# First attention's scores as three products over 64 rows each, and an earlier split of the next unit's first weight chunks

## The chip, the cores and the metric

The kernel runs on the 8 cores of one Trainium2 chip, every core with the same program and its own slice of the rows. The metric is the device time in microseconds of the slowest core. In the tables and rows below, PE is TensorE (the matrix engine), PEld its weight loads, DVE VectorE, ACT ScalarE, POOL GpSimd and SP the engine that issues the transfers. A difference of less than about 0.5% in the time of this kernel can't be told from none.

## The reference

A trunk of two layers over 1024 positions of width 1024. Layer 0 is a causal differential attention of 8 heads. Each head has two sub-heads of 64 numbers; queries and keys are normed per sub-head, and a head's weights are the softmax of the first sub-head less lambda times the softmax of the second:

```python
s = jnp.einsum('bqhd,bkhd->bhqk', qi, k) * scale - sub_slopes * dist
p = jax.nn.softmax(where(dist >= 0, s, -inf)).reshape(bsz, A_HEADS, 2, Q_BLOCK, seq)
a = p[:, :, 0] - lam * p[:, :, 1]
o = rms_norm(einsum('bhqk,bkhe->bqhe', a, v), a_subln_g) * (1 - lambda_init) * silu(z)
h = h + gate * (o @ a_w_out)
```

From h, one shared set of keys and values is made, and layer 1 is an attention over a window of 128 positions with 16 query heads that read it. Shift, scale and gate of every sub-layer come from a product of the conditioning vector with large weight matrices ("ada" below), whose sums are formed on VectorE.

## The kernel before

**Numbers in two halves.** TensorE takes a rounded form of float32 (fp32r) at a quicker pace than float32. To keep the precision, most operands are kept as a rounded high half and the remainder, the low half, and a product is the sum of high x high, high x low and low x high (`three`, L611 to L615).

**Units and chunks.** The first attention is worked off in units, one head each (u = 0 to 7). In unit u, TensorE projects 1024 rows, in eight tiles (`project`), with that head's weights, which come as eight chunks of 128 x 512, numbers 8u to 8u + 7. A chunk is loaded by SP into one of four `raw` buffers (`load_w`), ScalarE writes its high half (`split_high`, L1012) into one of 11 places of a ring, and VectorE or GpSimd writes its low half (`split_low`, L436). A load into a `raw` buffer waits for the low half of the chunk four before it. Even chunks of the next unit are split by GpSimd, the odd ones by VectorE.

**One head behind.** While TensorE projects head u, it also does the attention of head h = u - 1: four visits `scores(h, t, c)`, for two tiles of queries (t) and two halves of the keys (c), then the turning of the weights (`turn_weights`, L677) and their product with the values (`weigh`, L686). VectorE takes the masked maximum of each score tile (L1534), ScalarE the exponentials (L1064), VectorE combines the two sub-heads (L1551).

**The scores before.** The keys' buffer `kk[:, s, :]` holds, for sub-head s, the high half in 64 rows and the low half in the other 64. For this the low half is written to the other 64 rows than those it was read from, in two operations of 64 rows (L1510, L1511), and so is the high half (L1056, L1057). The queries stand twice: `qd` holds each sub-head's 64 numbers two times side by side, four tiles are turned (`turn_queries`, L641), and high and low half of the queries have all 128 rows. A visit is then two products of 128 rows for each sub-head, four in all (L667, L668), and has all four combinations of halves in it.

**The order** is written out by hand, engine by engine; semaphores hold the engines together. At the border of two units, TensorE does `scores(h, 0, 0)`, projects tile 0 of the new unit with all eight chunks (each chunk waited for by its low half), and then turns the second half of the keys (`turn_keys`, L652), for which VectorE has to have normed them (`group_sums`, `group_norm`, L1482 to L1499). VectorE also has one sum of "ada" (`later_modulation`, L1452) between most of its other steps.

**The end of the first attention.** After unit 7, TensorE multiplies the heads' outputs with the out weights (`out_a`, chunks 64 to 79; the chunks from 72 on are loaded in pairs into `raw_out`), and between these does the scores of head 7. `turn_last_out` (L701), `gate_as_rows` (L808), `turn_rows` (L860) are its steps there that depend on VectorE and ScalarE. In the second attention, `b_scores` (L931) multiplies with 64 rows at a time: the products for key head 0 use rows 0 to 63, those for key head 1 rows 64 to 127.

Of the kernel before, what the change touches and what calls it, by code (L numbers as in the profile page):

```python
# [88 lines left out]
def flat(t):  # L89
    return t.rearrange("p a n -> p (a n)")  # L90
# [17 lines left out]
def build(nc, x_rows, par, par_rows, dist_a, dist_b, ada_w, w_all, w_b, w_kv, out):  # L108
    ctx = ExitStack()
    with ctx:  # L110
# [44 lines left out]
        qd = sb("qd", [P, 4, 2, HD])  # L155
# [286 lines left out]
        def _(sp):  # L442
# [64 lines left out]
            for u in range(1, A_HEADS):  # L507
                k = 8 * (u + 1)
                for c in range(4):
                    load_w(k + c)  # L510
                if u == 1:

                    load_w(k + 4)
                    load_w(k + 5)
                    load_w(k + 6)
                    for i in range(2):
                        load_ada(2, i)
                else:
# [4 lines left out]
                    load_w(k + 5)  # L523
                    if u + 1 < A_HEADS:
                        load_ada(u + 1, 0)
                    load_w(k + 6)
# [25 lines left out]
        def _(pool):  # L552
# [29 lines left out]
            for u in range(1, A_HEADS):  # L582
                gate_clamp(u)
                gate_silu(u)
                if u == 1:

                    pool.wait_ge(w_low[0], KD + 1)
                    split_low(pool, 2 * KD + 2)
                else:
                    halve(u)  # L590

                    pool.wait_ge(w_low[0], 4 * (u + 1))
                    for k in range(8 * (u + 1), 8 * (u + 2), 2):
                        split_low(pool, k)
# [14 lines left out]
        def _(pe):  # L609
# [227 lines left out]
            out_a(0, 1, range(5, 6))  # L837
# [4 lines left out]
            out_a(0, 1, range(6, h))  # L842
# [4 lines left out]
            out_a(1, 1, range(0, 4))  # L847
# [41 lines left out]
            out_a(1, 1, range(4, h))  # L889
# [27 lines left out]
            project_gates(0, 0)  # L917
# [4 lines left out]
            mm.then_inc(b_turned, 1)  # L922
            S_BANK = (4, 6)
# [84 lines left out]
        def _(act):  # L1008
# [37 lines left out]
            def queries_high(h):  # L1046
                act.wait_ge(q_turned, h + 1)

                at_least(act, scored, 4 * h)
                act.activation(qst[:, 0, :, :], groups(ps[:, B_KQ, :], P), ACT.Identity, scale=gqk[:, 0:1]).then_inc(q_high, 1)  # L1050
# [181 lines left out]
            for u in range(2, A_HEADS):  # L1232
# [8 lines left out]
                out_high(h - 1)  # L1241
                exps(h, 0)
                copy_out(u, 1)
                copy_out(u, 2)
# [6 lines left out]
                roots(2 * u)  # L1251
                copy_out(u, 4)
                weights_out(h, 1)
                split_high(k + 8)
# [3 lines left out]
                split_high(k + 9)  # L1258
                out_roots(h)
                split_high(k + 10)  # L1260
# [10 lines left out]
            for j in range(8, 10):  # L1271
                split_high(k + j)
            keys_high(2 * h + 1)
            split_high(k + 10)
            out_high(h - 1)
# [163 lines left out]
        def _(dve):  # L1439
# [46 lines left out]
            def group_norm(g):  # L1486
# [4 lines left out]
                if g % 2 == 0:  # L1491

                    at_least(dve, q_turned, h)
                    dve.tensor_tensor(qd[:, :, :, :], groups(flat(st[:, Q0:Q0 + 2, :]), HD).unsqueeze(2).to_broadcast([P, 4, 2, HD]),
                                      rs[:, 0:4].unsqueeze(2).unsqueeze(3).to_broadcast([P, 4, 2, HD]),
                                      ALU.mult).then_inc(q_normed, 1)
                    first = 4
# [3 lines left out]
            def queries_low(h):  # L1501
                dve.wait_ge(q_high, h + 1)
                dve.scalar_tensor_tensor(out=flat(qst[:, 1, :, :]), in0=ps[:, B_KQ, :], scalar=gqk[:, 0:1],
                                         in1=flat(qst[:, 0, :, :]).bitcast(F32), op0=ALU.mult, op1=ALU.subtract).then_inc(q_split, 1)

            def keys_low(g):
# [3 lines left out]
                dve.tensor_tensor(kk[HD:P, 0, c], ps[0:HD, B_KQ, :], kk[0:HD, 0, c].bitcast(F32), ALU.subtract)  # L1510
                dve.tensor_tensor(kk[0:HD, 1, c], ps[HD:P, B_KQ, :], kk[HD:P, 1, c].bitcast(F32), ALU.subtract).then_inc(k_split, 1)  # L1511
# [188 lines left out]
            for u in range(2, A_HEADS):  # L1700
# [3 lines left out]
                if u > 2:  # L1704
                    split_low(dve, k + 5)
                    group_sums(2 * h + 1)
                    split_low(dve, k + 7)
# [10 lines left out]
                masked_max(h, 1, 0, 1)  # L1718
                later_modulation(u, 3)
                for s in range(2):  # L1720
                    masked_max(h, 1, 1, s)
                later_modulation(u, 4)
# [3 lines left out]
                group_norm(2 * u)  # L1726
                later_modulation(u, 6)
                queries_low(u)
                split_low(dve, k + 9)
# [4 lines left out]
                later_modulation(u, 7)  # L1734
# [4 lines left out]
            split_low(dve, k + 5)  # L1739
# [6 lines left out]
            keys_low(2 * h + 1)  # L1746
            split_low(dve, k + 9)
            out_low(h - 1)
# [175 lines left out]
            dve.tensor_copy(gcol[:, :, :], mod[:, M_B_GATE:M_B_GATE + KD].unsqueeze(2).to_broadcast([P, KD, P])).then_inc(gate_cols, 1)  # L1924
# [4 lines left out]
            b_sink_logits(0)  # L1929
            b_masked_max(2)  # L1930
# [97 lines left out]
```

## Time and profile before

| | |
|---|---|
| median of 3 runs | 457.62 us (456.47 to 458.34) |
| the profiled execution | 457.1 us |
| its span, slowest core (core 0) | 454.1 us |
| spans of the 8 cores | 449.0 to 454.1 us |
| busy share PE / PEld / DVE / ACT / POOL | 94% / 82% / 77% / 58% / 17% |
| chain that ended last, by engine | PE 68%, DVE 19%, ACT 5%, DMA 3% |

The span is counted from a core's first to its last instruction; the time of the execution is 3.0 us more than the longest span. The page's chain of waits goes back from the last instruction: at each step to what released it. Idle time of an engine is given with what ended it.

### The profile page before, as it was taken

To read this page: it belongs to the slowest core of one execution; us is meant where nothing else is said; L and a number is where in the kernel's file an instruction comes from. 1 tells how busy PE (TensorE), PEld (TensorE's weight loads), DVE (VectorE), ACT (ScalarE), POOL (GpSimd) and SP (SyncE) were. 2 spreads that over 40 slices of the span, in tenths; PEclk is the share of its full clock that TensorE was granted. 3 is DMA by queue.
4 is the path that set the end of the run, shared out by engine and by line. 5 is a ranking of instruction groups with operands and counts; after the bars stand their busy time and mean duration, and the time that the engine had idled before them with its cause. 6 is when DMAs were issued, how large, how long until landed. Compare 5 with 4: busy or idle time off the path is not lost.

```text
span 454.1 us, 7666 instructions; the slowest of 8 cores (449.0 to 454.1 us)
## 1 busy us (share of the span) xinstructions
PE 429.1 (94%) x2728; PEld 370.6 (82%) x2728; DVE 351.1 (77%) x753; ACT 264.3 (58%) x614; POOL 78.6 (17%) x80
## 2 busy tenths in 40 slices
PE   5799899999999999999999999998999899998996
PEld 3788788998899799789969978996998686486862
DVE  1579995878997988989798898979868766587542
ACT  5777766665465474646547454654745847574730
POOL 0000042020023103303210330321033360000110
PEclk9999999999999999999999999999999899999999
DMA  8999982154435743752765376367406947719201
GB/s 200 314 321 340 315 232 61 25 137 113 147 94 162 209 154 105 188 205 94 169 205 157 99 201 193 94 167 205 140 24 156 316 166 211 287 58 276 95 0 46
DMA packets 28261, 75.85 MB, mean 167 GB/s; under 512 B 3008, under 2 KB 3264, under 8 KB 27968
## 3 DMA queue, kind: packets, MB, share of 16 engines
q1 hardware_dynamic: 28224, 75.37, 56.0%
q8 instruction: 21, 0.34, 0.3%
q14 instruction: 16, 0.13, 0.1%
HBM read 74.84 MB, written 0.52 MB: 166 GB/s over the span
## 4 chain that ended last, share of the span: by engine, by line
PE 68%; DVE 19%; ACT 5%; DMA 3%; issue 3%; SPq 1%; DVEq 0%; ACTq 0%
PE ps L613 12%; PE ps L615 12%; PE ps L614 12%; PE ps L869 6%; PE ps L686 6%; DVE w_lo L436 5%; DMA ada<-ada_w 3%; PE ps L667 3%; PE ps L677 3%; PE ps L668 3%; DVE adabuf L1452 2%; DVE ada L1452 2%; DVE e L1534 2%; PE ps L955 2%; PE ps L883 2%
## 5 line engine op out<-in xcount | busy, mean ns | idle before, releaser
L613 PE MATMUL ps<-w_hi,u_hi 128*128 128x256 f32 (+1 forms) x512 | 163.6, 320 | 5.3 <-DVE w_lo L436 3.1
L615 PE MATMUL ps<-w_hi,u_lo 128*128 128x256 f32 (+1 forms) x512 | 158.8, 310 | 0.0
L614 PE MATMUL ps<-w_lo,u_hi 128*128 128x256 f32 (+1 forms) x512 | 158.7, 310 | 0.0
L613 PEld LDWEIGHTS ps<-w_hi,u_hi 128*128 128x128 f32 x512 | 97.6, 191 | 14.9 <-DVE w_lo L436 6.1
L614 PEld LDWEIGHTS ps<-w_lo,u_hi 128*128 128x128 f32 x512 | 97.6, 191 | 5.6 <-issue 0.5
L615 PEld LDWEIGHTS ps<-w_hi,u_lo 128*128 128x128 f32 x512 | 97.4, 190 | 5.4
L1452 DVE CUSTOM_DVE_ANT_0 adabuf<-adabuf,c_silu,prm 128x1024 f32<-128x1024 f32 x52 | 82.0, 1579 | 0.0
L1064 ACT ACTIVATE e<-e,negm 128x1024 f32<-128x1024 f32 (+1 forms) x31 | 33.8, 1093 | 27.2 <-DVE negm L1534 27.2
L1012 ACT ACTIVATE w_hi<-raw 128x512 fp32r<-128x512 f32 x68 | 40.9, 622 | 14.7 <-DMA raw<-w_all 14.5
L436 POOL TENSOR_TENSOR w_lo<-raw,w_hi 128x512 fp32r<-128x512 f32 x27 | 37.8, 1401 | 62.3 <-ACT w_hi L1012 62.3
L1030 ACT ACTIVATE st<-ps 128x256 f32<-128x256 f32 x64 | 24.2, 387 | 29.7 <-PE ps L615 29.4
L436 DVE TENSOR_TENSOR w_lo<-raw,w_hi 128x512 fp32r<-128x512 f32 x41 | 35.9, 883 | 0.6 <-ACT w_hi L1012 0.3
L667 PE MATMUL ps<-kk,qst 128*128 128x512 f32 (+1 forms) x64 | 26.2, 410 | 2.4 <-issue 1.9
L686 PE MATMUL ps<-st,aT 128*128 128x128 f32 x226 | 27.7, 275 | 0.0
L686 PEld LDWEIGHTS ps<-st,aT 128*128 128x128 f32 x226 | 26.6, 192 | 0.2 <-ACT aT L1073 0.2
L668 PE MATMUL ps<-kk,qst 128*128 128x512 f32 (+1 forms) x64 | 25.0, 390 | 0.0
L1534 DVE CUSTOM_DVE_ANT_0 e<-ps,bias,negm 128x512 f32<-128x512 f32 x31 | 22.1, 748 | 2.9 <-PE ps L668 2.6
L1534 DVE CUSTOM_DVE_ANT_0 e<-ps,bias 128x512 f32<-128x512 f32 (+1 forms) x31 | 18.8, 625 | 4.6 <-PE ps L668 3.2
L1510 DVE TENSOR_TENSOR kk<-ps,kk 64x512 fp32r<-64x512 f32 x16 | 10.9, 684 | 14.2 <-ACT kk L1057 14.1
L566 POOL TENSOR_SCALAR ez<-ez 128x256 f32<-128x256 f32 x8 | 3.4, 426 | 99.0 <-ACT st L1030 99.0
L1551 DVE SCALAR_TENSOR_TENSOR e<-e,ratio 128x1024 f32<-128x1024 f32 (+1 forms) x15 | 19.3, 1289 | 0.5
L737 PE MATMUL ps<-x_diag,x_row 128*128 128x128 f32 x128 | 15.8, 280 | 3.7 <-DVE x_diag L1586 2.8
(254 smaller groups left out, 729.7 us busy)
## 6 DMA issues: line engine op xcount, KB each, us to landing
adabuf<-ada_w SPq DMA_DIRECT2D x52, 512.0 KB, 4.7
raw<-w_all SPq DMA_DIRECT2D x68, 256.0 KB, 4.4
wb_ring<-w_b SPq DMA_DIRECT2D x15, 512.0 KB, 11.3
ada<-ada_w SPq DMA_DIRECT2D x12, 512.0 KB, 13.5
x_row<-x_rows SPq DMA_DIRECT2D x8, 512.0 KB, 10.4
raw_out<-w_all SPq DMA_DIRECT2D x4, 512.0 KB, 7.9
raw<-w_b SPq DMA_DIRECT2D x3, 512.0 KB, 12.2
wb_u<-w_b SPq DMA_DIRECT2D x3, 512.0 KB, 16.7
```

What stands on the lines that cost most here:

```text
L436: eng.tensor_tensor(w_lo[:, w_slot(k), :], raw_chunk(k), w_hi[:, w_slot(k), :].bitcast(F32), ALU.subtract).then_inc(w_low[k % 2], 1)
L613: pe.matmul(o, s_hi, w_hi[:, s, t], start=start, stop=False)
L614: pe.matmul(o, s_hi, w_lo[:, s, t], start=False, stop=False)
L615: return pe.matmul(o, s_lo, w_hi[:, s, t], start=False, stop=stop)
L667: pe.matmul(o, qst[:, 0, 2 * t + s, :], kk[:, s, lo:hi], start=True, stop=False)
L668: mm = pe.matmul(o, qst[:, 1, 2 * t + s, :], kk[:, s, lo:hi], start=False, stop=True)
L686: mm = pe.matmul(weighed_out(h, t), turned_weights(h, t)[:, j * P:(j + 1) * P], st[:, V0 + NT * (h % 2) + j, :], start=(j == t), stop=(j = ...
L869: mm = pe.matmul(ps[:, bank, :], rows[:, c, :], wb_chunk(n), start=(c == 0), stop=(c == KD - 1))
L1012: act.activation(w_hi[:, w_slot(k), :], raw_chunk(k), ACT.Copy).then_inc(w_high[k % 2], 1)
L1064: act.activation(e, e, ACT.Exp, scale=-1.0, bias=negm[:, t, s:s + 1], accum_out=lsum[:, t, s:s + 1]).then_inc(exped, 1)
L1452: dve.tensor_tensor_reduce(weights, weights, c_silu[:, :], 1.0, prm[:, C_ADAB + j:C_ADAB + j + 1], ALU.mult, ALU.add, mod[:, j:j + 1]).the ...
L1534: dve.tensor_tensor_reduce(e, ps[:, score_bank(h, t, c) + s, lo - FW * c:hi - FW * c], bias[:, t, lo:hi], -1.0, negm[:, t, 2 + s:3 + s] if ...
```

## The change

1. **Scores.** `kk[:, 0, :]` now holds the high halves of both sub-heads (sub-head 0 in rows 0 to 63, sub-head 1 in rows 64 to 127) and `kk[:, 1, :]` the low halves, each written by one operation of 128 rows. The queries stand once (`qd` and `qst` are half as large), two tiles are turned instead of four. A visit has six products of 64 rows: high x high, high x low, low x high, each for sub-head 0 in rows 0 to 63 and sub-head 1 in rows 64 to 127, in turn, into two PSUM banks. The combination low x low is no longer there.
2. **Splits.** Of the next unit's chunks, the first three (k + 8 to k + 10) are split in the middle of the unit and not at its end; VectorE takes the low halves of k + 8, 9, 10, 11 and 13, GpSimd only those of k + 12 and 14. Chunk k + 5 is thus no longer split at the start of a unit, and the "ada" sum that stood ahead of the first masked maxima stands behind them.
3. **End of the first attention.** ScalarE writes the keys' high half ahead of the chunks from 72 on; one more step of `out_a` stands ahead of `turn_last_out(0)` and of `turn_rows(0)`, one less behind each.
4. **Second attention.** The last two of eight steps of `project_gates(0, 0)` stand behind the turning of queries and keys; a copy on VectorE stands behind the first two `b_masked_max` instead of ahead.

```diff
@@ tensor: turn_queries, scores @@
-                for j in range(4):
-                    mm = pe.transpose(ps[:, B_KQ, j * P:(j + 1) * P], qd[:, j, :, :].rearrange("p a n -> p (a n)"), ident[:, :])
+                for t in range(2):
+                    mm = pe.transpose(ps[:, B_KQ, t * P:(t + 1) * P], qd[:, t, :], ident[:, :])
...
-                for s in range(2):
-                    o = ps[:, score_bank(h, t, c) + s, lo - FW * c:hi - FW * c]
-                    pe.matmul(o, qst[:, 0, 2 * t + s, :], kk[:, s, lo:hi], start=True, stop=False)
-                    mm = pe.matmul(o, qst[:, 1, 2 * t + s, :], kk[:, s, lo:hi], start=False, stop=True)
+                for n, (q_half, k_half) in enumerate(((0, 0), (0, 1), (1, 0))):
+                    for s in range(2):
+                        o, d = ps[:, score_bank(h, t, c) + s, lo - FW * c:hi - FW * c], slice(s * HD, (s + 1) * HD)
+                        mm = pe.matmul(o, qst[d, q_half, t, :], kk[d, k_half, lo:hi], start=(n == 0), stop=(n == 2))
@@ tensor: end of the first attention @@
-            out_a(0, 1, range(5, 6))
+            out_a(0, 1, range(5, h))
             turn_last_out(0)
...
             gate_as_rows(range(KD)).then_inc(gate_rows, 1)
-            out_a(0, 1, range(6, h))
...
-            out_a(1, 1, range(0, 4))
+            out_a(1, 1, range(0, 5))
...
-            out_a(1, 1, range(4, h))
+            out_a(1, 1, range(5, h))
@@ scalar: keys_high; vector: keys_low @@
-                act.activation(kk[0:HD, 0, c], ps[0:HD, B_KQ, :], ACT.Copy)
-                act.activation(kk[HD:P, 1, c], ps[HD:P, B_KQ, :], ACT.Copy).then_inc(k_high, 1)
+                act.activation(kk[:, 0, c], ps[:, B_KQ, :], ACT.Copy).then_inc(k_high, 1)
...
-                dve.tensor_tensor(kk[HD:P, 0, c], ps[0:HD, B_KQ, :], kk[0:HD, 0, c].bitcast(F32), ALU.subtract)
-                dve.tensor_tensor(kk[0:HD, 1, c], ps[HD:P, B_KQ, :], kk[HD:P, 1, c].bitcast(F32), ALU.subtract).then_inc(k_split, 1)
+                dve.tensor_tensor(kk[:, 1, c], ps[:, B_KQ, :], kk[:, 0, c].bitcast(F32), ALU.subtract).then_inc(k_split, 1)
@@ gpsimd, in each unit from 2 on @@
-                    for k in range(8 * (u + 1), 8 * (u + 2), 2):
+                    for k in range(8 * (u + 1) + 4, 8 * (u + 2), 2):
                         split_low(pool, k)
@@ sync, in each unit from 2 on @@
-                    for i in range(2, ADA_UNIT - 1):
+                    for i in range(2, ADA_UNIT - 2):
                         load_ada(u, i)
                     load_w(k + 4)
+                    load_ada(u, ADA_UNIT - 2)
+                    load_w(k + 5)
+                    load_w(k + 6)
                     load_ada(u, ADA_UNIT - 1)
...
```

**VectorE at the border of two units.** In these rows kk are the keys' low halves, w_lo the low half of a weight chunk, adabuf an "ada" sum, e a masked maximum of the scores, and n_ssum and st the first and last step of the norm of the keys. Before:

```order
L1510 TENSOR_TENSOR kk<-ps,kk 64x512
L1511 TENSOR_TENSOR kk<-ps,kk 64x512
L436 TENSOR_TENSOR w_lo<-raw,w_hi 128x512
L1452 ISA adabuf,mod<-adabuf,c_silu,prm 128x1024
L1452 ISA mod 128x1
L1534 ISA e,negm<-ps,bias 128x512
...
L436 TENSOR_TENSOR w_lo<-raw,w_hi 128x512
L1482 TENSOR_REDUCE n_ssum<-sq 128x8
L1484 TENSOR_SCALAR n_var<-n_ssum 128x8
L436 TENSOR_TENSOR w_lo<-raw,w_hi 128x512
...
L1499 TENSOR_TENSOR st<-st,n_rs 128x512
```

And after the change, in the same place:

```order
L1508 TENSOR_TENSOR kk<-ps,kk 128x512
L436 TENSOR_TENSOR w_lo<-raw,w_hi 128x512 x2
L1531 ISA e,negm<-ps,bias 128x512
...
L1451 ISA adabuf,mod<-adabuf,c_silu,prm 128x1024
L1451 ISA mod 128x1
L436 TENSOR_TENSOR w_lo<-raw,w_hi 128x512
L1481 TENSOR_REDUCE n_ssum<-sq 128x8
...
L1497 TENSOR_TENSOR st<-st,n_rs 128x512
```

The masked maxima have moved ahead of the "ada" sum, one of two chunks that were split behind them now stands ahead of them, and the other, chunk 7 of the unit, has moved from inside the norm to ahead of it.

**ScalarE behind unit 7.** w_hi are high halves of chunks, from raw_out those from 72 on, kk the keys' high half and oT_hi that of a head's output. Before:

```order
L1012 ACTIVATE w_hi<-raw 128x512
L1012 ACTIVATE w_hi<-raw_out 128x512 x2
L1056 ACTIVATE kk<-ps 64x512
L1057 ACTIVATE kk<-ps 64x512
L1012 ACTIVATE w_hi<-raw_out 128x512
L1103 ACTIVATE oT_hi<-ps,prm 128x256
L1012 ACTIVATE w_hi<-raw_out 128x512 x3
```

After:

```order
L1013 ACTIVATE w_hi<-raw 128x512
L1057 ACTIVATE kk<-ps 128x512
L1103 ACTIVATE oT_hi<-ps,prm 128x256
L1013 ACTIVATE w_hi<-raw_out 128x512 x6
L1064 ACTIVATE e,lsum<-e,negm 128x1024 x2
```

The keys and the head's output no longer stand behind chunks of raw_out.

## Rows read from the trace of the kernel before

**Rows 1.** Cores: span, mean granted TensorE clock.

```profile
core 0: 454.1 us, clock 0.992
...
core 6: 453.1 us, clock 0.991
```

**Rows 2.** Waits of TensorE on core 0: us in total, times, longest us.

```profile
PE ps L613 <- DVE w_lo L436: 3.1, 5, 1.3
...
PE ps L667 <- issue: 1.9, 1, 1.9
PE ps L652 <- DVE st L1499: 1.3, 5, 0.3
...
PE ps L701 <- DVE ob L1778: 0.9, 2, 0.7
PE ps L860 <- ACT h_hat L1309: 0.9, 1, 0.9
```

**Rows 3.** The same waits on core 6, from 110 to 380 us.

```profile
PE ps L667 <- issue: 1.9, 2, 1.8
PE ps L613 <- DVE w_lo L436: 1.4, 5, 0.6
```

**Rows 4.** Timeline, TensorE: start, us, line, idle before; a visit of scores.

```profile
195.36 0.40 PE L667 MATMUL ps<-kk,qst 128*128 128x512 f32 x1
...
196.30 0.39 PE L613 MATMUL ps<-w_hi,u_hi 128*128 128x512 f32 x1
```

**Rows 5.** Timeline, TensorE: products of 256 columns, full rows, then `b_scores` with 64 rows.

```profile
397.82 7.07 PE L883 MATMUL ps<-wkv,ukv 128*128 128x256 f32 x32
...
412.44 0.40 PE L878 MATMUL ps<-raw_r,ub_lo 128*128 128x512 f32 x1
412.77 1.13 PE L931 MATMUL ps<-kT_b,qT_b 64*128 64x256 f32 x8
413.83 0.50 PE L876 MATMUL ps<-wb_u_r,ub_hi 128*128 128x512 f32 x1
414.17 0.39 PE L877 MATMUL ps<-wb_u_r,ub_hi 128*128 128x512 f32 x1
```

**Rows 6.** Timeline, TensorE at the border of units 4 and 5.

```profile
223.79 0.47 PE L667 MATMUL ps<-kk,qst 128*128 128x512 f32 x1
...
224.79 0.39 PE L613 MATMUL ps<-w_hi,u_hi 128*128 128x512 f32 x1
...
229.23 0.50 PE L613 MATMUL ps<-w_hi,u_hi 128*128 128x512 f32 x1 [0.87 <-DVE w_lo L436]
...
231.85 0.66 PE L652 MATMUL ps<-ident,st 128*128 128x128 f32 x4 [0.26 <-DVE st L1499]
```

**Rows 7.** Timeline, VectorE at the same border.

```profile
223.72 1.63 DVE L436 TENSOR_TENSOR w_lo<-raw,w_hi 128x512 fp32r<-128x512 f32 x1
225.28 1.27 DVE L1452 CUSTOM_DVE_ANT_0 adabuf<-adabuf,c_silu,prm 128x1024 f32<-128x1024 f32 x1
...
226.59 0.69 DVE L1534 CUSTOM_DVE_ANT_0 e<-ps,bias 128x512 f32<-128x512 f32 x1
...
227.82 1.36 DVE L436 TENSOR_TENSOR w_lo<-raw,w_hi 128x512 fp32r<-128x512 f32 x1
...
229.89 0.68 DVE L436 TENSOR_TENSOR w_lo<-raw,w_hi 128x512 fp32r<-128x512 f32 x1
...
231.10 0.69 DVE L1499 TENSOR_TENSOR st<-st,n_rs 128x512 f32<-128x512 f32 x1
```

**Rows 8.** Timeline, GpSimd at the same border.

```profile
223.52 1.29 POOL L436 TENSOR_TENSOR w_lo<-raw,w_hi 128x512 fp32r<-128x512 f32 x1 [1.25 <-ACT w_hi L1012]
```

**Rows 9.** Loads of weight chunks from 110 to 345 us.

```profile
DMA to landing us min/median/max: 2.7/4.6/6.1
```

**Rows 10.** Timeline, ScalarE behind unit 7, core 0.

```profile
351.97 1.15 ACT L1012 ACTIVATE w_hi<-raw_out 128x512 fp32r<-128x512 f32 x2 [2.67 <-DMA raw_out<-w_all]
```

**Rows 11.** Stretches on core 0: width, busy time per engine, granted clock, DMA share.

```profile
357.00:360.00 3.00, 3.00 (x9) 2.33 (x8) 2.86 (x8) 2.02 (x3) 0.91 (x1) 0.50 1.01 322
```

More of the change, by code:

```diff
@@ L154, in build @@
         sq = sb("sq", [P, 6, P])
-        qd = sb("qd", [P, 4, 2, HD])
+        qd = sb("qd", [P, 2, P])
         zc = sb("zc", [P, 2, P])
@@ L590, in _ @@
                     halve(u)
-                    pool.wait_ge(w_low[0], 4 * (u + 1))
-                    for k in range(8 * (u + 1), 8 * (u + 2), 2):
+                    pool.wait_ge(w_low[0], 4 * u + 6)
+                    for k in range(8 * (u + 1) + 4, 8 * (u + 2), 2):
                         split_low(pool, k)
@@ L916, in _ @@
             pe.wait_ge(ub_low, 1)
-            project_gates(0, 0)
+            project_gates(0, 0, range(6))
             turn_b_queries(1)
@@ L922, in _ @@
             mm.then_inc(b_turned, 1)
+            project_gates(0, 0, range(6, KD))
             S_BANK = (4, 6)
@@ L1049, in queries_high @@
                 at_least(act, scored, 4 * h)
-                act.activation(qst[:, 0, :, :], groups(ps[:, B_KQ, :], P), ACT.Identity, scale=gqk[:, 0:1]).then_inc(q_high, 1)
+                act.activation(qst[:, 0, 0:2, :], groups(ps[:, B_KQ, 0:2 * P], P), ACT.Identity, scale=gqk[:, 0:1]).then_inc(q_high, 1)
             def keys_high(g):
@@ L1241, in _ @@
                 out_high(h - 1)
+                split_high(k + 8)
                 exps(h, 0)
                 copy_out(u, 1)
+                split_high(k + 9)
                 copy_out(u, 2)
@@ L1251, in _ @@
                 roots(2 * u)
+                split_high(k + 10)
                 copy_out(u, 4)
                 weights_out(h, 1)
-                split_high(k + 8)
                 copy_out(u, 5)
@@ L1270, in _ @@
             split_high(k + 7)
-            for j in range(8, 10):
+            keys_high(2 * h + 1)
+            out_high(h - 1)
+            for j in range(8, 11):
                 split_high(k + j)
-            keys_high(2 * h + 1)
-            split_high(k + 10)
-            out_high(h - 1)
             for j in range(11, 14):
@@ L1493, in group_norm @@
                     at_least(dve, q_turned, h)
-                    dve.tensor_tensor(qd[:, :, :, :], groups(flat(st[:, Q0:Q0 + 2, :]), HD).unsqueeze(2).to_broadcast([P, 4, 2, HD]),
-                                      rs[:, 0:4].unsqueeze(2).unsqueeze(3).to_broadcast([P, 4, 2, HD]),
-                                      ALU.mult).then_inc(q_normed, 1)
+                    dve.tensor_tensor(groups(flat(qd[:, :, :]), HD), groups(flat(st[:, Q0:Q0 + 2, :]), HD),
+                                      rs[:, 0:4].unsqueeze(2).to_broadcast([P, 4, HD]), ALU.mult).then_inc(q_normed, 1)
                     first = 4
@@ L1502, in queries_low @@
                 dve.wait_ge(q_high, h + 1)
-                dve.scalar_tensor_tensor(out=flat(qst[:, 1, :, :]), in0=ps[:, B_KQ, :], scalar=gqk[:, 0:1],
-                                         in1=flat(qst[:, 0, :, :]).bitcast(F32), op0=ALU.mult, op1=ALU.subtract).then_inc(q_split, 1)
+                dve.scalar_tensor_tensor(out=flat(qst[:, 1, 0:2, :]), in0=ps[:, B_KQ, 0:2 * P], scalar=gqk[:, 0:1],
+                                         in1=flat(qst[:, 0, 0:2, :]).bitcast(F32), op0=ALU.mult, op1=ALU.subtract).then_inc(q_split, 1)
             def keys_low(g):
@@ L1704, in _ @@
                 if u > 2:
-                    split_low(dve, k + 5)
+                    later_modulation(h, 7)
+                    split_low(dve, k + 7)
                     group_sums(2 * h + 1)
-                    split_low(dve, k + 7)
                     group_norm(2 * h + 1)
@@ L1718, in _ @@
                 masked_max(h, 1, 0, 1)
+                dve.wait_ge(w_low[0], 4 * u + 4)
+                split_low(dve, k + 8)
                 later_modulation(u, 3)
@@ L1721, in _ @@
                     masked_max(h, 1, 1, s)
+                split_low(dve, k + 9)
                 later_modulation(u, 4)
@@ L1726, in _ @@
                 group_norm(2 * u)
+                split_low(dve, k + 10)
                 later_modulation(u, 6)
                 queries_low(u)
-                split_low(dve, k + 9)
                 out_variance(h)
@@ L1733, in _ @@
                 split_low(dve, k + 11)
-                later_modulation(u, 7)
+                split_low(dve, k + 13)
             h, k = A_HEADS - 1, 8 * A_HEADS
@@ L1746, in _ @@
             keys_low(2 * h + 1)
+            out_low(h - 1)
             split_low(dve, k + 9)
-            out_low(h - 1)
             for s in range(2):
@@ L1929, in _ @@
             b_sink_logits(0)
+            dve.tensor_copy(gcol[:, :, :], mod[:, M_B_GATE:M_B_GATE + KD].unsqueeze(2).to_broadcast([P, KD, P])).then_inc(gate_cols, 1)
             b_masked_max(2)
```

6 lines of the change are left out of this document (removed).

## The prediction

> **What bounds the kernel now.** The first views are the busy shares and the chain that ended last, both in the table above: TensorE is busy 94% of the span and has most of the chain. So a change is worth what it takes from TensorE's own work, and what it takes from the gaps between. The second view is TensorE's list of waits. On core 0, behind the start, the low half of a weight chunk costs 3.1 us in five waits, the norm of the keys (st) 1.3 in five, one wait ahead of scores 1.9, the turning of the last head's output 0.9 and of the rows 0.9 [rows 2]. Since the slowest core sets the time, the same list is read on the core that will come out last: core 6 waits 1.9 ahead of scores, and 1.4 for chunks [rows 3]; its span is 1.0 shorter than core 0's [rows 1]. The third view is the timeline. One visit of scores is four products in 196.30 - 195.36 = 0.94 us, without a gap on either side [rows 4]. At the border of two units, 24 products of 512 columns at 0.23 (5.5 us) take from 224.79 to 231.85 = 7.06: 1.6 us are lost to the two waits, idle 0.87 and 0.26 and the slow restarts [rows 6].
>
> **The scores, TensorE's own work.** The change makes four products of 128 rows into six of 64. The nearest rows are `b_scores` [rows 5]. There a float32 product stands as two records, and with full rows a record of 256 columns takes 7.07 / 32 = 0.22 us. The eight records with 64 rows would need 1.73 in line, but the next product starts after 413.83 - 412.77 = 1.06. So those for rows 0 to 63 run beside those for rows 64 to 127, as four pairs (0.86). But the visit costs more than its pairs: from 412.44 to 414.17 there are 1.73 us, with two full products in them (0.46) and the visit; 1.27 - 0.86 = 0.41 go to emptying the array on the way in and on the way out. Turnings and full float32 products have no such price: the visit of rows 4 and the products around a turning [rows 6] follow at their usual pace.
>
> So a new visit of 512 columns is three pairs at 0.235 and 0.41: 1.115 us. Before it is 0.94 where nothing breaks the stream [rows 4], and 224.79 - 223.79 = 1.00 at the border [rows 6], which holds too for the one behind the turned weights. The visit of 384 columns, scaled, goes from 0.71 to 0.94. Per head: 2 x 0.115 + 0.175 + 0.23 = 0.635 more. Two of four turnings of queries go: four turnings take 0.66 with the tail of the last [rows 6], so about 0.23 less. Net +0.40 a head, x 8 = 3.2; head 7 does two visits back to back and pays one passage less: **+2.8 us**.
>
> A page of the Trainium skill weighs against this part: TensorEngine Tiling (Array Packing), section Key Properties, says that changing the tiling mode drains TensorE. The trace agrees, with 0.41 us a visit. The same page's section Theoretical Speedup gives up to 2x for a contraction of 64 or less; by that alone a visit would be 0.7 and the scores 13 us less than in my sum.
>
> **The border of units (five, ahead of units 3 to 7).** Before, VectorE's masked maximum starts at 226.59, though the scores end at about 225.0: a split (1.63, slowed while GpSimd holds its own for 1.29) and the "ada" sum (1.27) stand ahead [rows 7, 8]. Then two maxima (1.23) and chunk 5's split; TensorE waits until 229.23. The norm ends at 231.79. After: the maxima start at 225.0 and end at 226.25; "ada" sum to 227.5; chunk 7's split, 0.68 where GpSimd is silent [rows 7], to 228.2. From the end of chunk 5's split (229.1) to st's end is 2.7 before, with ScalarE's roots in it, and chunk 7's split hid behind those; the same 2.7 from 228.2 gives 230.9. TensorE arrives at 223.79 + 1.115 + 5.5 = 230.4. It finds all eight chunks (chunk 7 is wanted at 229.7), waits 0.5 for st, and loses 0.6 with the restart. Before, the loss per border is (3.1 + 1.3) / 5 idle and 0.4 of restarts = 1.3 on core 0 [rows 2] and, with 1.4 for chunks [rows 3], 0.95 on core 6. Gain: 0.7 x 5 = 3.5 on core 0, **-1.8 us** on core 6.
>
> Moving two splits from GpSimd to VectorE costs VectorE 2 x 0.68, hidden: it saves one keys' operation of about 0.7 per half, and GpSimd stands in its way twice less. If that cover fails, the combining step ahead of `turn_weights` would be late. The moved loads cost nothing: each still follows the low half four chunks earlier, now sooner. All but one: chunk 7's load follows the low half of k + 11, which stays at the end, and its landing is the unknown. It takes 2.7 to 6.1, 4.6 in the median [rows 9]. I take the low end, as the queue is empty by then (issued near 223.2, landed 225.9, high half 226.5, VectorE there at 227.5); at the median the split is 0.9 late, at the upper end 2.4.
>
> **The end of the first attention.** The 1.9 us ahead of scores come from ScalarE: the keys' high half stands behind chunk 72, which ScalarE waits 2.67 for on core 0 [rows 10]. That order goes, and keys stand first: **-1.9 us** on cores 0 and 6. Late next are the masked maxima, but TensorE has 2 us of out products for them. Core 0 also loses time behind the wait, at half clock (0.50, that is 1.2 of 2.4 GHz) from 357 to 360 [rows 11], after 1.9 us of idleness: eight products at 0.43 instead of 0.23, 1.6 us; core 6 shows no such stretch there and is not credited. Further on, one out product of 0.69 moves ahead of the turned output (wait 0.7 longest) and of the turned rows (0.9) [rows 2]. The first move gives back 0.3 of its 0.7, because the gate's turning then leaves 0.3 less cover for the output's halves than before; the second shortens a wait of 0.9 to 0.3. **-1.1 us.** The reordering of the second attention I count at nothing: TensorE runs without waiting there, and the moved copy has idle VectorE time on both sides; bounds -0.5 to +0.5.
>
> **Sum.** Core 6: +2.8 - 1.8 - 1.9 - 1.1 = -2.0, from 453.1 to 451.1. Core 0: +2.8 - 3.5 - 1.9 - 1.6 - 1.1 = -5.3, to 448.8. So core 6 sets the end, 3.0 below the longest span of before. The profiled execution is 457.1, 0.5 below the median of the runs and inside their spread; 457.1 - 3.0 = 454.1, and I forecast **454.2 us**.
>
> **Rivals.**
> - *The border gets worse (slower than before).* Chunk 7's split now stands ahead of the sums, so st waits for a landing that it did not depend on. For it: rows 9, and the loads of eight cores at once. Against: the load is alone in its queue. It decides from a landing of about 3.8 us. At the median 0.9 x 5 = 4.5 more, 458.7; in between median and upper end, 1.6 x 5 = 8, 462. I write 460.5.
> - *Halves do not run side by side* for rounded operands, which rows 5 do not show: a visit is 6 x 0.235 + 0.41 = 1.82, per head 2.4 more than in my sum, x 8 = 19: 473. Against: rows 5 show pairs, on the same row halves.
> - *The passage costs little* because the operands' type does not change here, as it does in rows 5: without it -13 on TensorE, of which waits for VectorE take back a third: 445.
> - *The change does not do what it says at the end:* the transfers behind chunk 72 stay late, and the wait moves from the scores to the out products: -1.9 goes, 456.1.
>
> **How the numbers follow.** Forecast 0.52 (own range 451.5 to 457), worse border 0.15, no pairs 0.05, cheap passage 0.12, end not relieved 0.16. Within 0.5% of the median is 455.3 to 459.9 (what a measurement here can't tell from no change). Faster: 0.39 of the forecast's 0.52, all of the cheap passage, little of the last: 0.53. Slower: no pairs, and 0.09 of the border: 0.14. Same: 0.33. The range 449.0 to 460.5 leaves out no pairs, two thirds of the cheap passage and about a third of the worse border, 0.18.
>
> **What would show it.** Right: L669 in visits of 1.1 us with pairs starting together; no wait of L613 for w_lo; a wait of about 0.5 for st at each border; no wait ahead of the two last score visits, and half clock gone from 357 to 360 on core 0; waits at `turn_last_out` and `turn_rows` below 0.4. Wrong: visits of 0.7 or of 1.8; waits for st above 1 us; a new wait of the combining step; or one core late for a cause at its start, which no edit touches.

## The result, and the profile after

The kernel after takes 450.86 us (median of 4 runs, 450.17 to 451.96) where the kernel before took 457.62 in the runs that the forecast started from, and 457.82 with one more run beside these: a ratio of 0.9855 with a 95% interval of 0.9825 to 0.9884. So it is faster by 6.8 us against 457.62, and the forecast was 3.4. The profiled execution took 450.67 us. The spans of the cores, after (before: [rows 1]):

```profile
core 0: 446.5 us, clock 1.000
core 1: 448.7 us, clock 0.992
...
core 6: 445.7 us, clock 1.000
```

The longest span falls by 5.4 us, from 454.1 to 448.7, and the time around it from 3.0 to 2.0. The list of TensorE's waits on core 1, now the last core (total, times, longest; before: [rows 2, 3]):

```profile
PE ps L722 <- DVE c_bc L1576: 5.1, 1, 5.1
...
PE ps L653 <- DVE st L1497: 0.8, 5, 0.2
PE ps L702 <- DVE ob L1777: 0.4, 2, 0.2
...
PE ps L860 <- ACT h_hat L1308: 0.2, 1, 0.2
```

The waits for weight chunks (w_lo) and the wait ahead of scores are gone. The norm of the keys (st) is waited for at each of five borders, 0.16 to 0.2 each. On core 2 a wait is new:

```profile
PE ps L678 <- DVE e L1548: 1.6, 2, 1.4
```

That is the combining step, late in two units (core 3 has 0.6 there, the other cores nothing that their lists show).

The timeline of TensorE (core 0; start, us) at the border that [rows 6] show, with the next unit's first scores as the last row:

```profile
222.58 0.28 PE L616 MATMUL ps<-w_hi,u_lo 128*128 128x256 f32 x1
222.79 0.96 PE L669 MATMUL ps<-kk,qst 64*128 64x512 f32 x6
223.68 0.50 PE L614 MATMUL ps<-w_hi,u_hi 128*128 128x512 f32 x1
224.01 0.39 PE L615 MATMUL ps<-w_lo,u_hi 128*128 128x512 f32 x1
...
229.63 0.66 PE L653 MATMUL ps<-ident,st 128*128 128x128 f32 x4 [0.21 <-DVE st L1497]
...
261.93 0.50 PE L669 MATMUL ps<-kk,qst 64*128 64x512 f32 x2
```

Six products are through in 223.68 - 222.79 = 0.89 us, so they run as three pairs (0.70). The entry takes 0.21 where the products before follow each other at 0.12, and the restart 0.33 in place of 0.23. The visit thus costs 0.89 + 0.09 + 0.10 = 1.08, and 0.38 of it is passage. One unit takes 261.93 - 222.79 = 39.14.

VectorE at the same border (before: [rows 7]):

```profile
220.65 0.69 DVE L1508 TENSOR_TENSOR kk<-ps,kk 128x512 fp32r<-128x512 f32 x1 [1.13 <-ACT kk L1057]
221.26 0.68 DVE L436 TENSOR_TENSOR w_lo<-raw,w_hi 128x512 fp32r<-128x512 f32 x1
222.21 1.43 DVE L436 TENSOR_TENSOR w_lo<-raw,w_hi 128x512 fp32r<-128x512 f32 x1 [0.27 <-ACT w_hi L1013]
223.79 0.69 DVE L1531 CUSTOM_DVE_ANT_0 e<-ps,bias 128x512 f32<-128x512 f32 x1
...
225.02 1.28 DVE L1451 CUSTOM_DVE_ANT_0 adabuf<-adabuf,c_silu,prm 128x1024 f32<-128x1024 f32 x1
...
226.26 0.69 DVE L436 TENSOR_TENSOR w_lo<-raw,w_hi 128x512 fp32r<-128x512 f32 x1
...
228.88 0.69 DVE L1497 TENSOR_TENSOR st<-st,n_rs 128x512 f32<-128x512 f32 x1
```

The first masked maximum starts 0.11 behind TensorE's first product after the scores (223.79 against 223.68). Before, it was 226.59 - 224.79 = 1.80 [rows 6, 7]. This number is called the lag below; the experiments follow it, and what it does to the norm of the keys behind it.

In the runs of part 1 alone, of parts 2 to 4 the first time, of the old end and of the products in line, many cores ran at a lower granted clock for a part of the time, in the kernel before too, so of these runs only cores and stretches at full clock are compared.

### The profile page after: what moved, and what is told of

It is laid out like the page before. It is cut to its first block, busy times and chain, and to the rows that moved or that the text cites. A ratio compares the mean times of both kernels' runs of the same rounds, so it can differ in the third digit from the quotient of the medians.

```text
span 448.7 us, 7736 instructions; the slowest of 8 cores (445.7 to 448.7 us)
## 1 busy us (share of the span) xinstructions
PE 429.4 (96%) x2776; PEld 362.0 (81%) x2776; DVE 334.1 (74%) x749; ACT 252.6 (56%) x598; POOL 63.3 (14%) x68
## 4 chain that ended last, share of the span: by engine, by line
PE 75%; DVE 14%; ACT 4%; DMA 4%; issue 2%; SPq 1%; DVEq 0%
PE ps L614 15%; PE ps L615 14%; PE ps L616 14%; PE ps L869 6%; PE ps L669 6%; PE ps L687 5%; DMA ada<-ada_w 4%; PE ps L678 3%; DVE adabuf L1451 2%; DVE ada L1451 2%; PE ps L653 2%; DVE w_lo L436 2%; PE ps L956 2%; PE ps L883 2%; DVE u_lo L430 2%
## 5 line engine op out<-in xcount | busy, mean ns | idle before, releaser
L614 PE MATMUL ps<-w_hi,u_hi 128*128 128x256 f32 (+1 forms) x512 | 166.1, 324 | 2.2 <-DVE u_lo L430 2.2
L1451 DVE CUSTOM_DVE_ANT_0 adabuf<-adabuf,c_silu,prm 128x1024 f32<-128x1024 f32 x52 | 76.7, 1477 | 2.7 <-DMA adabuf<-ada_w 2.6
L436 DVE TENSOR_TENSOR w_lo<-raw,w_hi 128x512 fp32r<-128x512 f32 x53 | 40.5, 770 | 2.2 <-ACT w_hi L1013 2.2
L436 POOL TENSOR_TENSOR w_lo<-raw,w_hi 128x512 fp32r<-128x512 f32 x15 | 23.3, 1568 | 62.8 <-ACT w_hi L1013 62.8
L669 PE MATMUL ps<-kk,qst 64*128 64x512 f32 (+1 forms) x192 | 29.2, 410 | 0.0
L669 PEld LDWEIGHTS ps<-kk,qst 64*128 64x128 f32 x192 | 15.5, 184 | 8.6 <-issue 6.3
L738 PE MATMUL ps<-x_diag,x_row 128*128 128x128 f32 x128 | 16.8, 294 | 5.2 <-DVE x_in L1593 3.3
L738 PEld LDWEIGHTS ps<-x_diag,x_row 128*128 128x128 f32 x128 | 16.2, 207 | 6.2 <-issue 3.7
L1508 DVE TENSOR_TENSOR kk<-ps,kk 128x512 fp32r<-128x512 f32 x16 | 11.1, 692 | 12.9 <-ACT kk L1057 12.9
```

What stands on the lines that cost most here:

```text
L436: eng.tensor_tensor(w_lo[:, w_slot(k), :], raw_chunk(k), w_hi[:, w_slot(k), :].bitcast(F32), ALU.subtract).then_inc(w_low[k % 2], 1)
L614: pe.matmul(o, s_hi, w_hi[:, s, t], start=start, stop=False)
L669: mm = pe.matmul(o, qst[d, q_half, t, :], kk[d, k_half, lo:hi], start=(n == 0), stop=(n == 2))
L738: mm = pe.matmul(ps[:, x_bank(t) + d // 4, (d % 4) * P:(d % 4 + 1) * P], x_row[:, t, d * P:(d + 1) * P], x_diag[:, t, :], start=True, stop ...
L1451: dve.tensor_tensor_reduce(weights, weights, c_silu[:, :], 1.0, prm[:, C_ADAB + j:C_ADAB + j + 1], ALU.mult, ALU.add, mod[:, j:j + 1]).the ...
```

## The experiments

The table has what the runs below gave. The lag is read at one border, ahead of unit 5, on core 0 (the row of the first maximum less the row of the product behind the visit). The unit is the mean, over 8 cores and units 3 to 7, from a unit's first scores to the next unit's.

| kernel | lag, us | unit, us | time against before, 95% interval |
|---|---|---|---|
| before | 1.80 | 39.62 | 1 |
| after (parts 1 to 4) | 0.11 | 39.17 | 0.9855 (0.9825 to 0.9884) |
| parts 2, 3, 4 | 2.36 | 41.25 | 1.0169 (1.0135 to 1.0204) |
| parts 1, 3, 4 | 0.42 | 39.03 | 0.9866 (0.9839 to 0.9892) |
| ... keys' low half in two operations | 1.13 | 39.14 | 0.9899 (0.9855 to 0.9943) |
| ... both halves in two operations | 1.86 | 39.74 | 0.9983 (0.9958 to 1.0008) |
| before, parts 3, 4, ada sum earlier | 0.58 | 41.5 | 1.0267 (1.0235 to 1.0300) |
| after, chunk 7 inside the norm | 0.11 | 38.79 | 0.9838 (0.9812 to 0.9865) |
| parts 1, 3, 4, visits joined | 0.42 | 38.54 | 0.9823 (0.9799 to 0.9847) |
| after, chunk 7 inside, visits joined | 0.11 | 38.33 | 0.9787 (0.9756 to 0.9818) |

**Part 1 alone** (the scores, turnings, `queries_*` and `keys_*` of the diff; every other line as before).

> The kernel before with part 1 of the change alone: scores as six products of 64 rows, queries turned plain, keys' halves in one operation each; the order of splits, loads and the end stays that of before. Theory A (the scores cost TensorE time and the whole gain is from the order): in the trace of after a head's visits take 0.53 us more and its turnings 0.21 less, so +0.32 x 8 = 2.6 us; the waits at the borders stay as before, so 457.8 + 2.6 = 460.4, between 459 and 461.5, slower than the kernel before. Theory B (the time that the scores free on VectorE and ScalarE, some 1.4 us per unit, is what takes the waits at the borders away): the borders lose 2 us or more less over the run, and the time comes out at 458 or below.

On the cores at full clock the span was 446.9 in the mean, 450.8 for such cores of the kernel before. In units 4 to 7, where the granted clock was 0.97 to 1.00, a unit took 39.05 in the mean and 38.7 at the least, and of the chunk waits one was left (0.7 us, on core 3). Theory A, on which the forecast stood, falls, and theory B holds: part 1 alone brings nearly the whole gain.

**Parts 2, 3 and 4 without part 1**, run twice; the numbers are those of the second run.

> The change without its part 1: scores as before (four products of 128 rows, queries and keys laid out as before), with the new order of splits and loads, of the end and of the second attention. Theory A (parts add up): the kernel after less the 2.6 us that its scores cost TensorE, so 450.9 - 2.6 = 448.3, between 447 and 449.5. Theory B (the new order needs the VectorE time that part 1 sets free): VectorE has two splits more per unit (1.36 us) and no keys' operation less, the combining step ahead of the turned weights comes late in most units on every core (on cores 2 and 3 it already does in the kernel after, by up to 1.4 us), or the norm at the border does; at 0.5 to 1.0 us a unit this is 451 to 454.

> The change without its part 1 once more, since the first run's times were taken on a chip whose cores mostly ran at a lower granted clock, the kernel before too. There the cores at full clock took 456.4 to 460.9 us, 8 us more than the same cores in the kernel before, with the maxima at the border 2 us late. Theory A (VectorE's chain at the border, longer by two splits and not shortened by part 1, costs 2.5 us a unit): 461 to 464, a ratio of 1.010 to 1.018 to the kernel before. Rival (the 8 us came from the disturbed chip): a ratio below 1.0.

Slower than before by 1.7%: 462.96 us, against 456.24 for the kernel before, run beside it. TensorE's waits on core 0:

```profile
PE ps L653 <- DVE st L1499: 8.2, 5, 1.7
...
PE ps L614 <- DVE w_lo L436: 3.1, 5, 0.6
...
PE ps L668 <- DVE negm L1534: 1.3, 2, 1.0
```

And VectorE and GpSimd at the border ahead of unit 5, where the product behind the scores starts at 227.42:

```profile
224.92 0.68 DVE L1510 TENSOR_TENSOR kk<-ps,kk 64x512 fp32r<-64x512 f32 x1 [1.30 <-ACT kk L1058]
225.62 0.69 DVE L1511 TENSOR_TENSOR kk<-ps,kk 64x512 fp32r<-64x512 f32 x1
226.34 3.41 DVE L436 TENSOR_TENSOR w_lo<-raw,w_hi 128x512 fp32r<-128x512 f32 x2
229.78 0.69 DVE L1534 CUSTOM_DVE_ANT_0 e<-ps,bias 128x512 f32<-128x512 f32 x1
...
226.21 2.99 POOL L436 TENSOR_TENSOR w_lo<-raw,w_hi 128x512 fp32r<-128x512 f32 x2 [11.11 <-ACT w_hi L1013]
```

The keys come late, two splits stand behind them, and the maxima start 2.36 late. Part of the lag goes with GpSimd: its two splits begin just ahead of VectorE's two, and these take 3.41. In the kernel after, the keys are done before GpSimd begins (at 221.80), and the same two splits take 0.68 and 1.43. Theory B names the place (the norm at the border more than the combining step), but its first price was too small: a unit is 41.25 - 39.62 = 1.6 longer than before, 8.2 us in five, with the scores as cheap as before.

**The old end in the kernel after** (parts 3 and 4 undone).

> The kernel after with the order of the end of the first attention and of the second attention as before (parts 3 and 4 undone). Theory A: the wait ahead of head 7's scores and the longer waits of the turned output and the turned rows come back: the mean over the cores of these stretches was 0.63 + 0.70 + 0.46 + 0.58 = 2.4 us longer before, so 450.9 + 2.4 = 453.3, between 452.5 and 454.5. Rival: the end was late only because the units before it were, and the freed time of ScalarE and VectorE closes it without the reordering: within 0.7 us of 450.9.

The two waits of the end are back on core 0:

```profile
PE ps L702 <- DVE ob L1778: 1.1, 2, 0.9
PE ps L861 <- ACT h_hat L1309: 0.9, 1, 0.9
```

By the timelines the way from the turned output to the first turned rows takes 8.51 against 8.05 in the kernel after, and on to the second 11.76 against 11.18: 1.0 us together. But from head 7's first scores to its last two visits it is 10.23 on every core, as in the kernel after; before it was 9.9 to 12.0. So the wait of 1.9 ahead of the scores does not come back with the old order of ScalarE, and the whole effect is 1.0: less than half of the 2.4 that theory A expected, and more than the rival's 0.7. In the run of part 1 alone, which has the old order too, the same stretch is 10.23 on seven cores and 10.86 on one.

**Products of a visit in line** instead of in turn:

```diff
-for n, (q_half, k_half) in enumerate(((0, 0), (0, 1), (1, 0))):
-    for s in range(2):
+for s in range(2):
+    for n, (q_half, k_half) in enumerate(((0, 0), (0, 1), (1, 0))):
```

> The kernel after with the six products of a visit in another order: all three of sub-head 0 (rows 0 to 63), then all three of sub-head 1 (rows 64 to 127). Theory A (the pairs run side by side because they alternate between the row halves): without the alternation a visit of 512 columns takes three products of 0.235 more at most, 1.8 us in place of 1.08, so 0.7 x 3 + 0.53 = 2.6 a head and 21 us in all: 472, or about half of that if the last product of one row half overlaps the first ones of the other. Rival (the engine fills both halves whatever the order, since weights for one half load while the other multiplies): visits stay at 1.1 and the time within 2 us of 450.9.

The profiled execution took 451.58, with all cores at full clock. The visit (core 0):

```profile
222.78 0.97 PE L669 MATMUL ps<-kk,qst 64*128 64x512 f32 x6
223.68 0.50 PE L614 MATMUL ps<-w_hi,u_hi 128*128 128x512 f32 x1
```

0.90 us, as in the kernel after. The rival holds: the order of the products within the visit does not matter.

**Parts 1, 3 and 4 without part 2**, and on top of it the keys' low half in two operations of 64 rows:

```diff
-dve.tensor_tensor(kk[:, 1, c], ps[:, B_KQ, :], kk[:, 0, c].bitcast(F32), ALU.subtract).then_inc(k_split, 1)
+dve.tensor_tensor(kk[0:HD, 1, c], ps[0:HD, B_KQ, :], kk[0:HD, 0, c].bitcast(F32), ALU.subtract)
+dve.tensor_tensor(kk[HD:P, 1, c], ps[HD:P, B_KQ, :], kk[HD:P, 0, c].bitcast(F32), ALU.subtract).then_inc(k_split, 1)
```

> Parts 1, 3 and 4 of the change without part 2: the new scores and the new order of the end, but splits and loads of chunks in the order of before. The run with part 1 alone had no chunk waits left where the clock was full, and half of its units there took 38.7 us against 39.09 in the kernel after, whose 0.2 wait for st and its restart come back in every unit. Theory A (VectorE's 1.9 us a unit that the scores set free removes the chunk waits, and part 2 then adds nothing): the same as the kernel after or up to 1.5 us faster, 449 to 451. Rival (part 2 is needed, the run with part 1 alone only profited from its disturbed clock): chunk waits of 1 us a unit come back, 454 to 456.

> The kernel of the run above, but VectorE writes the keys' low half in two operations of 64 rows again, as the kernel before did (2 x 0.69 us more of VectorE per unit, nothing else changed). Theory A (VectorE's time decides on the chunk waits): most of the waits for w_lo at the borders come back, 0.5 to 1.0 us a unit, so 2.5 to 5 us more than the run above. Rival (the gain is from ScalarE's shorter operations or from the shorter turning of queries): within 0.8 us of the run above.

Without part 2 the time is the same as with it (the intervals overlap). The low half in two operations moves the ratio by 0.0033, 1.5 us, and the unit by 0.11: less than theory A asked for, more than the rival's 0.8, and the intervals overlap. So the gain does not go with VectorE's busy time as such. VectorE at that border shows why:

```profile
222.95 0.69 DVE L1531 CUSTOM_DVE_ANT_0 e<-ps,bias 128x512 f32<-128x512 f32 x1
...
226.79 0.69 DVE L1496 TENSOR_TENSOR st<-st,n_rs 128x512 f32<-128x512 f32 x1
```

The product behind the scores starts at 221.82, so the lag is 1.13. The norm ends at 227.48, and TensorE turns the keys at 227.54, 0.37 behind its last product (227.17) where 0.23 is the usual pace. That pause is too short for the list, and the unit takes 38.87, where unit 2, which has no norm at its border, takes 38.68: this lag is where the cover ends. The next step goes beyond.

**Both halves of the keys in two operations** (ScalarE's high half too).

> The kernel with parts 1, 3 and 4, but both halves of the keys are written in two operations of 64 rows, ScalarE's high half (0.6 us more) and VectorE's low half (0.69 more). Theory A (what counts is how late VectorE starts the masked maxima of a new unit, a chain from the turned keys over the high half, the low half, one split and one ada sum: 1.70 us behind the scores in the kernel before, 0.40 with part 1, 1.11 with the low half alone in two operations): it starts 1.7 late here as in the kernel before, and the borders lose about what they lost there, 1.0 to 1.3 us against 0.35, so 3 to 5 us more than the kernel with parts 1, 3 and 4: 453 to 455. Rival (the rest of part 1, the queries at half size, is what freed the border): no more than 1 us above the run with the low half alone in two.

The gain is gone: 0.9983, which is 0.0117 or 5.3 us above parts 1, 3 and 4. The product behind the scores and the first maximum ahead of unit 5 (core 0):

```profile
223.92 0.50 PE L613 MATMUL ps<-w_hi,u_hi 128*128 128x512 f32 x1
...
225.78 0.69 DVE L1532 CUSTOM_DVE_ANT_0 e<-ps,bias 128x512 f32<-128x512 f32 x1
```

The norm is now waited for at all five borders, on every core, and chunks again on most (core 4):

```profile
PE ps L613 <- DVE w_lo L436: 1.5, 4, 0.6
PE ps L652 <- DVE st L1497: 1.3, 5, 0.3
```

With 0.6 us of ScalarE and 0.69 of VectorE given back ahead of the border, the lag is 225.78 - 223.92 = 1.86, as in the kernel before, and nothing else of part 1 was touched. A unit is 0.71 longer than without the two extra operations; some 0.2 of it is the second visit, whose keys come late too (unit 2 goes from 38.68 to 38.90), the rest is the border. This settles that the way of the keys through ScalarE and VectorE carries most of the gain, and that the queries at half size, which stayed, do not. How much ScalarE's half does by itself was not run.

**The ada sum earlier, scores as before:**

```diff
                 later_modulation(u, 6)
+                later_modulation(u, 7)
                 queries_low(u)
...
                 split_low(dve, k + 11)
-                later_modulation(u, 7)
```

> The kernel before with its scores, plus parts 3 and 4 and one moved line: the last ada sum of a unit stands ahead of the queries' low half, where VectorE waits 1.2 us for ScalarE, and not behind the last split. Theory A (the late start of the masked maxima at the border is all that the chunk waits come from): the start moves from 1.70 late to 0.4, the waits for chunks go, a unit takes 38.4 to 38.7, 1 us less than before, and the time is 457.6 - 5 - 1 to 2 at the end = 450.5 to 452, as much gain as the whole change without its scores. Rival (the sum pushes the chain behind it back by as much as it leaves: the queries' low half, the norm of the output and the keys' low half come later, or its own load is not there yet): lateness stays above 1.2, and the time is 454 to 457.

The lag falls to 0.58, and yet it is 2.7% slower. VectorE and TensorE (core 0):

```profile
227.03 1.29 DVE L1451 CUSTOM_DVE_ANT_0 adabuf<-adabuf,c_silu,prm 128x1024 f32<-128x1024 f32 x1 [2.86 <-DMA adabuf<-ada_w]
...
228.24 0.75 DVE L1502 SCALAR_TENSOR_TENSOR qst<-ps,gqk,qst 128x512 fp32r<-128x512 f32 x1
```

```profile
PE ps L652 <- DVE qst L1502: 10.0, 5, 3.2
```

The rival's last clause holds: the sum waits 2.86 for its load. The price is higher than it said, since the queries' low half stands behind it, and TensorE may turn the keys into the same PSUM bank only when the queries have been read. The lag is small there also because TensorE itself is late: it waits 0.90 ahead of the scores for the keys, whose low half ends at 233.42 where the scores start at 233.53. A small lag alone is not enough.

**Chunk 7's split inside the norm** (in the kernel after, one line of VectorE moved behind `group_sums`).

> The kernel after, with VectorE's split of chunk 7 back between the sums and the norm of the keys. Theory: TensorE's wait of 0.16 to 0.2 for st at each of five borders, with 0.2 for its slow restart, comes from this split standing ahead of the sums; ScalarE's roots (0.5 us of VectorE's waiting) then hide it, the unit goes from 39.09 to 38.7, and the run is 1.5 to 2.0 us faster than the kernel after, 449.1. Rival (the wait for st hangs on ScalarE, whose high half of chunk 7 waits for its load ahead of the roots): no gain, or chunk 7 becomes late itself; 450.9 to 452.

Units of 38.69 in 36 of 40 places, no wait for st, 0.9838. The theory holds in the trace; as a time the gain on the kernel after is 0.8 us by the ratios, less than the 1.5 to 2.0 expected, and the intervals overlap. Three cores wait once or twice for the combining step, 1.0 to 1.3 us in all.

**Two visits side by side**, first on parts 1, 3 and 4, then on the run above:

```diff
 scores(h, 0, 1)
-project(u, 1, range(4, KD))
 scores(h, 1, 0)
+project(u, 1, range(4, KD))
 project(u, 2, range(KD))
-turn_weights(h, 0)
 scores(h, 1, 1)
-project(u, 3, range(KD))
+project(u, 3, range(2))
+turn_weights(h, 0)
+project(u, 3, range(2, KD))
+project(u, 4, range(2))
 weigh(h, 0)
...
```

For heads 1 to 6 the visit (h, 1, 0) writes the banks of the turned weights, and two waits for the maxima are set to match; the rest of tile 4 follows `weigh`.

> The kernel of the first run of this set, with two visits of heads 1 to 6 set side by side: the visit for the second tile of queries and first half of keys follows the one before it at once, into the banks of the turned weights; the turning of the weights of tile 0 and their product with the values come a quarter to half a tile later. Theory (a visit costs 0.40 us over its three pairs for the change between 128 rows and 64 and back): one change fewer per head, 6 x 0.3 to 0.4 = 1.8 to 2.4 us faster than the first run of this set. Rival: the banks now wait for a maximum behind the combining step, and TensorE waits there for VectorE by 0.3 to 1 us a unit: no gain or up to 3 us slower.

> The kernel after with chunk 7's split inside the norm, and with two visits of heads 1 to 6 side by side. The first alone gave 0.9838 and units of exactly 38.69 in most places; the second took 0.39 from the shortest unit. Theory (the two add up, and the later turning of the weights also covers the combining step, which TensorE waited 1.0 to 1.3 for on three cores): units of 38.30 on every core, 448.6 - 2.4 = 446.2, between 445 and 447. Rival (the combining step stands behind VectorE's splits in the new order, and the next maximum behind it, which the banks now wait for): waits of 0.5 us or more a unit, 448 or above.

The joined visit in the second run (core 0):

```profile
229.83 1.50 PE L671 MATMUL ps<-kk,qst 64*128 64x512 f32 x12
231.26 0.50 PE L616 MATMUL ps<-w_hi,u_hi 128*128 128x512 f32 x1
```

231.26 - 229.83 = 1.43, where two visits apart take 0.89 and 0.71, which is 1.60; the entry and the restart that are saved come on top. The shortest unit falls from 38.68 to 38.29: one passage is 0.39 us. Both theories hold. The second run is the fastest kernel of the case: 445.35 us against 455.71 for the kernel before, run beside it; by the ratios it is 0.7%, some 3 us, below the changed kernel; its unit is 38.31 in 38 of 40 places. VectorE has its lag of 0.11 there, and the norm ends before TensorE comes.

## Why the prediction was right or wrong, step by step

**The scores: right, a little dear.** Pairs run side by side; a visit takes 1.08 (forecast 1.115), with a passage of 0.38 to 0.39 (0.41). From the last product ahead of a visit to the second one behind it, the four visits of a head go from 1.40, 1.40, 1.05 and 2.03 (with the turned weights) to 1.44, 1.55, 1.26 and 2.22: +0.59, and with the turnings' 0.22 taken off +0.37 a head instead of +0.40. Over eight heads, less one passage for head 7, that is 2.6 us in place of 2.8. That changing between the two tilings empties TensorE (the Trainium skill, TensorEngine Tiling (Array Packing), Key Properties) agrees with these rows.

**The border: the sum had the right sign, the cause was wrong.** The prediction read [rows 7] rightly: the maxima start late because a split and an ada sum stand ahead. It took part 2, which moves these, for the cure, and part 1's shorter keys for a cover that pays for the moved splits. The runs show it the other way round. Part 1 shortens the way from the turned keys to the maxima by 0.69 on VectorE, which the prediction had spent on the moved splits, and by 0.6 on ScalarE, which stands nowhere in its sum. ScalarE's two operations before, and VectorE's first behind them (core 0):

```profile
221.07 0.59 ACT L1056 ACTIVATE kk<-ps 64x512 fp32r<-64x512 f32 x1
221.67 0.59 ACT L1057 ACTIVATE kk<-ps 64x512 fp32r<-64x512 f32 x1
...
222.29 0.68 DVE L1510 TENSOR_TENSOR kk<-ps,kk 64x512 fp32r<-64x512 f32 x1 [0.69 <-ACT kk L1057]
```

And its one operation after:

```profile
220.02 0.60 ACT L1057 ACTIVATE kk<-ps 128x512 fp32r<-128x512 f32 x1
```

That alone is enough; part 2 without it (run with parts 3 and 4) makes the lag longer (2.36) and the kernel slower, and on top of part 1 it adds nothing that the time shows. That the two moved splits are "hidden" holds only with part 1, as the prediction said of its cover. That the kernel came out faster, as forecast, was thus in part luck: the two parts were made together, and the step that the sum put its border gain on makes the kernel 1.7% slower without part 1, parts 3 and 4 included.

**The border's size.** Forecast for core 6 over units 3 to 7: 2.0 for the scores less 1.8 for the border, about no change. Measured: 197.5 to 195.5, 2.0 less. Two terms were mis-sized. The loss after is 0.4 a border, not 0.6: chunk 7's load was there in time, and the unit that chunk 7 inside the norm leaves without a wait is 38.69 against 39.09. And the loss before was larger than the list of waits shows, because of restarts, and of pauses too short for the list: a unit without a loss would take 38.69 - 0.37 = 38.32 with the old scores, and core 6 took 39.50 in the mean, so 1.2 a border and not 0.95. One such pause is seen in unit 2, which has no border of this kind: before, its second visit starts 0.51 behind the product ahead of it where 0.23 is usual, and with both halves of the keys in two operations again it starts 0.52 behind where 0.32 is usual.

**The combining step** was named as what would fail; it did, on cores 2 and 3 [the row above], in two units each, and did not set the end.

**The end: right in effect, partly wrong in cause.** The wait of 1.9 ahead of scores is gone and the half clock of [rows 11] with it (core 0's granted clock is 1.000). But with ScalarE's old order it is gone too, and with part 1 alone on seven of eight cores (0.6 is left on one), so the reordering was not needed for it. Which edit of part 1 does it was not separated. The reorderings at the turned output and the turned rows give 1.0; forecast 1.1. The second attention moved by less than 0.1, as counted.

**Which core is last: wrong.** Core 6 was to set the end at 451.1; it came to 445.7, and core 1 is last at 448.7. Core 6's first projection starts 2.6 earlier than in the profile before, which no edit explains; and with the irregular waits gone, units are 39.1 on nearly every core, so a core that was late by its waits is not late any more. The term "slowest core -3.0" measured -5.4, and another 1.0 is time around the span. The measured 450.86 lies below the forecast's own range of 451.5 to 457, and inside the wider one, 449.0 to 460.5.

**The rivals.** The worse border did not come (waits for st stay at 0.2), pairs do run, the passage is not cheap. "The end is not relieved" misses too: the out products follow without a wait.

## What to carry to other kernels

Where an engine is a link in a chain, ask how late its result is against the moment when the bottleneck engine wants it, and how much of that lateness is covered, rather than how busy it is: here, against a lag of 0.42, a lag of 1.13 us cost 0.1 us a unit in the mean, and 1.86 cost 0.7 and with it the gain. An edit that only seems to make room (one operation of 128 rows for two of 64) can be worth more than the reordering that it makes room for, so time each part alone and the whole without it. Where a change of tiling costs a fixed passage, set the small products side by side: moving one visit beside another, with its banks and waits, saved 0.39 us a head.

## What the runs showed of the hardware that was not expected

TensorE started products of rows 64 to 127 beside those of rows 0 to 63 even where three products of the lower half stood ahead of them in the program: the visit in line takes 0.90 us, as the one in turn does. The Trainium skill (TensorE: Matmul & The Clock Gate, Part 3, The mechanism) states that matmuls start and end in program order. This trace differs: in strict order, at 0.235 a product, the first product of the upper half could start only with the third of the lower half, 0.47 later, and the visit would take at least 1.17 by this estimate. The six records start as three pairs, 0.01 apart within a pair; which half a record belongs to the trace does not name, so the evidence is the time of the visit. The measurement decides, for products that lie on different row halves.
